# Bank-by-bank waits, the first zb and u tiles in turns, and mixed chunks placed between the next zb tiles, in a decoder layer on eight cores

## The chip, the cores and the metric

The kernel runs on the eight cores of one Trainium2 chip. Each core computes one of the eight batch elements, with no exchange between cores. The metric is device time in microseconds (us) of the slowest core.

## The reference, cut to what matters

For one batch element, x is 2048 x 1024. One input projection feeds a latent attention (branch A), a chunked spatial gating unit (branch B) and two merge gates. The change lies almost wholly in branch B:

```python
h = x @ w_in + b_in                      # columns: c_q, c_kv, k_pe, z_a, u, v, z_b, g_a, g_b
y_a = mla_attention(c_q, c_kv, k_pe, ...) * silu(z_a)
# branch B, width 512 = 8 groups of 64, chunks of 128 tokens
u = gelu(u)
v = layer_norm(gelu(v), sgu_ln_g, sgu_ln_b)
mixed = einsum('gts,bcsgd->bctgd', tril(w_s), v_chunks) + b_s
y_b = u * mixed * silu(z_b)
merged = sigmoid(g_a) * (y_a @ w_oa) + sigmoid(g_b) * (y_b @ w_ob)
x = layer_norm(alpha * x + merged @ w_out, ln_g, ln_b)
```

## The kernel before, in words

Every engine has its own instruction stream, written by hand, with waits on counting semaphores between them; the order within each stream is the order in the code. Weights are loaded by SyncE (SP) into two staging buffers, cast to bf16 by GpSimd (POOL, L455) and kept in a ring of five slots. PSUM is one tensor `ps` of eight banks of 512 f32. The input, transposed, lies in `xTb` in bf16; `project` (L596) makes one tile of 128 outputs by 512 tokens with eight matmuls of 128x512 (L599).

The stages, in TensorE's order (`tensor`, L593):

1. Latents, rotary tables, and per 512 tokens (`tc` 0 to 3) `queries` (L652) and `expand` (L678). `expand` makes four key tiles in banks `KBANK` = 0, 1, 4, 5 and four value tiles in banks 2, 3, 7, 6. Banks 0 and 1 also hold the rotary halves of the queries, which VectorE (DVE) reads at L1066 and counts in `v_qx`. ScalarE (ACT, L894, L898, L902) and DVE (L1072, L1075, L1079) empty the other tiles; `a_k`, `v_k`, `a_vv`, `v_vv`, `a_qn`, `v_qn` count them.
2. Row sums of the mixing weights: two matmuls into banks 0 and 1 (L714); DVE adds them into `bias2` (L1104, eight instructions, `v_b2`).
3. The v tiles: 16 tiles of 128 tokens, tile t in bank 2 + t % 6 (L724). Before the first one TensorE waits until every earlier tile is out of PSUM (L709 to L720). DVE adds the bias into `vt[t % 4]` (L1115, `v_v1`), ACT applies gelu (L924), DVE takes statistics (L1121, L1125, L1132) with POOL between (L525, L527), ACT writes the normalised tile `vn` (L929, `a_nv`). DVE's L1115 of tile t waits for ACT's L929 of tile t - 4, since there are four `vt` buffers.
4. For p = 0 to 3 (a pair of groups each): four zb tiles in banks 0 to 2 by turns (L736), four u tiles in banks 3 to 5 (L741), then four mixed chunks in banks 6 and 7 (L748, eight matmuls of 128x128 with 64 weight columns each). ACT empties zb with silu (L936, `a_zb`) and u with gelu (L942, `a_u`); each function change loads a table. POOL multiplies u by zb (L534, `g_uz`). DVE makes `mt` from a mixed chunk (L1141, `v_mix`) and then multiplies it by u into `ybT` (L1147, `v_yb`). There are two `ub` buffers and one `mt`, so ACT's L942 of tile n waits for L1147 of tile n - 2. TensorE's mixed chunk n waits for L1141 of chunk n - 2 (two banks).
5. The za tiles (L780), each followed by one maximum sweep of the attention (L763). It starts when `a_zb`, `a_u` and `v_mix` stand at 16 (L770 to L772). Then the attention, the merge and the output projection with its layer norm.

ACT's stream is: all of step 3, then for each p its zb tiles 0 to 3, then its u tiles 0 to 3, then the za tiles. DVE's is: row sums, v tiles, then for each p and tc L1141 and L1147 in turn, then the sweeps' maxima. POOL's is: v statistics with the casts of ring slots 0 to 4 between, then for each p four L534 with `cast_group(2p+5)` behind the first and `cast_group(2p+6)` behind the last.

Of the kernel before, what the change touches and what calls it, by code (L numbers as in the profile page):

```python
# [113 lines left out]
def build():  # L114
# [22 lines left out]
    with ExitStack() as st:  # L137
# [57 lines left out]
        ub = [tmpf[:, (4 + i) * 512:(5 + i) * 512] for i in range(2)]  # L195
        mt = tmpf[:, 3072:3584]
# [12 lines left out]
        za = ZA[:, :].rearrange("p (c n) -> p c n", c=4)  # L209

# [234 lines left out]
        def pool(e):  # L445
# [83 lines left out]
            for p in range(4):  # L529
                for tc in range(NT):  # L530
                    n = 4 * p + tc
                    w.wait_ge(a_zb, n + 1)
                    w.wait_ge(a_u, n + 1)
                    e.tensor_tensor(out=ub[n % 2], in0=ub[n % 2], in1=zb[tc], op=ALU.mult).then_inc(g_uz, 1)  # L534
                    if tc == 0:
                        cast_group(2 * p + 5)
                cast_group(2 * p + 6)
# [55 lines left out]
        def tensor(e):  # L593
# [84 lines left out]
            def expand(tc):  # L678
                w.wait_ge(g_cast, kv_in)
                for i in range(4):  # L680
                    if i < 2:
                        w.wait_ge(v_qx, 4 * tc + 2 * i + 2)
                    elif tc < 3:
                        w.wait_ge(a_r, 4 * (tc + 1) + 4 - i)
                    else:
                        w.wait_ge(a_k, 8 + i + 1)
                        w.wait_ge(v_k, 8 + i + 1)
                    e.matmul(ps[:, KBANK[i], :], lhsT=wkv[:, i * 128:(i + 1) * 128], rhs=ckvn[tc % 2], start=True,
                             stop=True).then_inc(p_ex, 1)
# [19 lines left out]
            w.wait_ge(a_k, 16)  # L709
            w.wait_ge(v_k, 16)  # L710
            w.wait_ge(v_qx, 16)
            w.wait_ge(g_const, 8)
            for b in range(2):
                e.matmul(ps[:, b, :], lhsT=onesb[:, :], rhs=wsb[:, b * 512:(b + 1) * 512], start=True,  # L714
                         stop=True).then_inc(p_b2, 1)
            w.wait_ge(g_cast, v_in)
            w.wait_ge(a_qn, 24)
            w.wait_ge(v_qn, 8)
            w.wait_ge(a_vv, 8)
            w.wait_ge(v_vv, 8)  # L720
            for t in range(16):
                w.wait_ge(v_v1, t - 5)
                for dk in range(8):
                    i = e.matmul(ps[:, 2 + t % 6, :], lhsT=xTb[:, dk, t * 128:(t + 1) * 128], rhs=wV[:, dk, :],  # L724
                                 start=dk == 0, stop=dk == 7)
                i.then_inc(p_v, 1)


            w.wait_ge(v_b2, 8)
            w.wait_ge(v_v1, 16)  # L730
            for p in range(4):
                w.wait_ge(g_cast, g_in[2 * p])
                for tc in range(NT):
                    n = 4 * p + tc
                    w.wait_ge(a_zb, n - 2)
                    project(ring(2 * p), tc, ps[:, n % 3, :]).then_inc(p_zb, 1)  # L736
                w.wait_ge(g_cast, g_in[2 * p + 1])
                for tc in range(NT):
                    n = 4 * p + tc
                    w.wait_ge(a_u, n - 2)  # L740
                    project(ring(2 * p + 1), tc, ps[:, 3 + n % 3, :]).then_inc(p_u, 1)  # L741
                w.wait_ge(a_nv, 16)
                for tc in range(NT):
                    w.wait_ge(v_mix, 4 * p + tc - 1)
# [109 lines left out]
        def scalar(e):  # L854
# [34 lines left out]
            def expanded_out(tc):  # L889
# [6 lines left out]
                for i in range(4):  # L896
                    w.wait_ge(p_ex, 8 * tc + i + 1)
                    e.activation(out=kT[0:64, 2 * i, ts(tc)], in_=ps[0:64, KBANK[i], :], func=AF.Copy, scale=1.0).then_inc(a_k, 1)  # L898
# [32 lines left out]
            for p in range(4):  # L931
# [6 lines left out]
                for tc in range(NT):  # L938
                    n = 4 * p + tc
                    w.wait_ge(p_u, n + 1)  # L940
                    w.wait_ge(v_yb, n - 1)
                    e.activation(out=ub[n % 2], in_=ps[:, 3 + n % 3, :], func=AF.Gelu_apprx_tanh, bias=bm[:, 8 + p:9 + p],  # L942
                                 scale=1.0).then_inc(a_u, 1)
# [46 lines left out]
        def vector(e):  # L990
# [77 lines left out]
            def expanded_out(tc):  # L1068
# [28 lines left out]


            w.wait_ge(p_b2, 2)
            w.wait_ge(g_const, 9)  # L1100
            for g in range(8):
                p = g // 2
                rows = slice((g % 2) * 64, (g % 2) * 64 + 64)
                e.scalar_tensor_tensor(out=bias2[rows, p, :], in0=ps[rows, g // 4, (g % 4) * 128:(g % 4 + 1) * 128],  # L1104
                                       scalar=sg_b[rows, p:p + 1], in1=bias2[rows, p, :], op0=ALU.mult,
                                       op1=ALU.add).then_inc(v_b2, 1)

            w.wait_ge(d_bv, 16)
            w.wait_ge(g_rot, 8)
            for s_ in range(19):  # L1110
                if s_ < 16:
# [3 lines left out]
                    e.tensor_tensor(out=vt[t % 4], in0=ps[:, 2 + t % 6, :], in1=bvb, op=ALU.add).then_inc(v_v1, 1)  # L1115
# [20 lines left out]
            for p in range(4):  # L1136
                for tc in range(NT):
                    n = 4 * p + tc
                    w.wait_ge(p_mix, n + 1)
                    w.wait_ge(v_yb, n)  # L1140
                    e.scalar_tensor_tensor(out=mt.rearrange("f (k t) -> f k t", k=4),  # L1141
                                           in0=ps[:, 6 + tc % 2, :].rearrange("f (k t) -> f k t", k=4), scalar=sg_g[:, p:p + 1],
                                           in1=bias2[:, p:p + 1, :].broadcast_to([128, 4, 128]), op0=ALU.mult,
                                           op1=ALU.add).then_inc(v_mix, 1)
                    w.wait_ge(g_uz, n + 1)
                    w.wait_ge(v_mix, n + 1)
                    e.tensor_tensor(out=ybT[:, p, ts(tc)], in0=mt, in1=ub[n % 2], op=ALU.mult).then_inc(v_yb, 1)  # L1147
# [183 lines left out]
```

## Time and profile before

| what | value |
|---|---|
| median of 2 runs | 752.44 us (751.93 to 752.95) |
| the profiled execution's own time | 753.3 us |
| its span, slowest core (core 4) | 751.6 us |
| spans of the eight cores | 746.5 to 751.6 us |
| mean granted TensorE clock, core 4 | 0.967 |
| TensorE busy | 644.5 us, 86% of the span |
| VectorE busy | 435.8 us, 58% |
| ScalarE busy | 381.7 us, 51% |
| GpSimd busy | 238.8 us, 32% |

The span runs from the first to the last instruction of the slowest core; the execution's own time is 1.7 us more. Times within the span are counted from its start. Busy shares are averages over stages with different limits. TensorE's clock has two levels here: granted 1.00 is 2.4 GHz and granted 0.50 is 1.2 GHz; a stretch with a value between them has some of both.

### The profile page before, as it was taken

To read this page: it belongs to the slowest core of one execution; us is meant where nothing else is said; L and a number is where in the kernel's file an instruction comes from. 1 tells how busy PE (TensorE), PEld (TensorE's weight loads), DVE (VectorE), ACT (ScalarE), POOL (GpSimd) and SP (SyncE) were. 2 spreads that over 40 slices of the span, in tenths; PEclk is the share of its full clock that TensorE was granted. 3 is DMA by queue.
4 is the path that set the end of the run, shared out by engine and by line. 5 is a ranking of instruction groups with operands and counts; after the bars stand their busy time and mean duration, and the time that the engine had idled before them with its cause. 6 is when DMAs were issued, how large, how long until landed. Compare 5 with 4: busy or idle time off the path is not lost.

```text
span 751.6 us, 11326 instructions; the slowest of 8 cores (746.5 to 751.6 us)
## 1 busy us (share of the span) xinstructions
PE 644.5 (86%) x3150; PEld 291.1 (39%) x3210; DVE 435.8 (58%) x668; ACT 381.7 (51%) x662; POOL 238.8 (32%) x245
## 2 busy tenths in 40 slices
PE   2899979688878977888888988979999999999991
PEld 0333324233433544444343443424444444444440
DVE  5555787724444569888887878801222222226997
ACT  0646673654442357777777777784222222222332
POOL 4573333434441123121111110012444444352343
PEclk9999998989997989999999999999999999999996
DMA  8962034202111000010000000000643343412533
GB/s 258 299 213 81 22 101 126 85 17 68 57 57 57 29 1 1 2 58 1 2 1 1 1 0 1 1 2 0 190 153 133 141 155 126 147 51 85 197 141 140
DMA packets 26636, 60.14 MB, mean 80 GB/s; under 512 B 3152, under 2 KB 14928, under 8 KB 26448
## 3 DMA queue, kind: packets, MB, share of 16 engines
q1 hardware_dynamic: 26144, 58.96, 23.8%
q8 instruction: 29, 0.48, 0.3%
q10 hardware_dynamic: 432, 0.45, 0.2%
q14 instruction: 31, 0.25, 0.1%
HBM read 48.85 MB, written 8.39 MB: 76 GB/s over the span
## 4 chain that ended last, share of the span: by engine, by line
PE 64%; DVE 11%; issue 10%; ACT 9%; DMA 2%; POOL 1%; SPq 1%; DVEq 0%; ACTq 0%; POOLq 0%
PE ps L599 27%; PE ps L798 8%; PE ps L763 7%; PE ps L811 5%; ACT tmp L960 4%; PE ps L837 4%; PE ps L833 4%; PE ps L849 2%; DVE xTb L1212 2%; PE ps L613 2%; DVE xTb L1197 2%; ACT tmp L966 2%; DMA qT<-w_lat 2%; DVE ZA L1115 1%; ACT ZA L929 1%
## 5 line engine op out<-in xcount | busy, mean ns | idle before, releaser
L599 PE MATMUL ps<-xTb,wbf 128*128 128x512 bf16 x874 | 204.3, 384 | 15.6 <-DVE ZA L1115 7.6
L960 ACT ACTIVATE tmp<-ps 128x512 bf16<-128x512 f32 (+1 forms) x320 | 159.4, 531 | 52.7 <-PE ps L798 23.9
L798 PE MATMUL ps<-qT,kT 97*128 97x512 bf16 (+1 forms) x320 | 112.3, 352 | 32.7 <-ACT tmp L960 27.9
L599 PEld LDWEIGHTS ps<-xTb,wbf 128*128 128x128 bf16 x896 | 87.6, 99 | 119.9 <-issue 20.0
L1159 DVE TENSOR_REDUCE mx<-ps 128x2 f32<-128x1024 f32 x96 | 115.1, 1218 | 17.0 <-PE ps L763 15.4
L811 PE MATMUL ps<-tmp,Vp 128*128 128x512 bf16 (+3 forms) x299 | 104.2, 350 | 0.1
L1183 DVE SCALAR_TENSOR_TENSOR Vp<-Vp,ps 128x512 f32<-128x512 f32 x32 | 22.0, 688 | 126.6 <-PE ps L837 126.6
L763 PE MATMUL ps<-kT,qT 96*128 96x512 bf16 (+2 forms) x320 | 90.3, 351 | 3.2 <-DVE mx L1159 3.0
L552 POOL TENSOR_TENSOR tmp<-tmp,ZA 128x512 f32<-128x512 f32 x16 | 20.2, 1264 | 205.5 <-ACT tmp L969 205.5
L1163 DVE TENSOR_REDUCE mx<-ps 128x1 f32<-128x128 f32 (+3 forms) x128 | 56.6, 485 | 34.6 <-PE ps L766 34.5
L798 PEld LDWEIGHTS ps<-qT,kT 97*128 97x128 bf16 x320 | 31.0, 97 | 101.8 <-issue 94.5
L564 POOL TENSOR_TENSOR kT<-Vp 128x512 bf16<-128x512 f32 x32 | 40.5, 1267 | 82.6 <-DVE Vp L1185 82.6
L976 ACT ACTIVATE Vp<-ps,bmh 128x512 f32<-128x512 f32 x32 | 22.0, 687 | 85.6 <-PE ps L599 85.6
L849 PE MATMUL ps<-qT,kT 128*128 128x512 bf16 x251 | 55.1, 379 | 2.0 <-DVE Vp L1185 1.7
L599 PE MATMUL ps<-xTb,YB 128*128 128x512 bf16 (+1 forms) x157 | 39.7, 406 | 15.3 <-POOL xTb L455 10.4
L455 POOL CAST wbf<-wst 128x1024 bf16<-128x1024 f32 x36 | 38.4, 1079 | 38.0 <-PE ps L599 33.7
L986 ACT ACTIVATE xTb<-xTb,small 128x1024 bf16<-128x1024 f32 x16 | 18.4, 1149 | 48.7 <-DVE small L1201 48.7
L811 PEld LDWEIGHTS ps<-tmp,Vp 128*128 128x128 bf16 x320 | 31.4, 98 | 23.5 <-issue 0.6
L979 ACT ACTIVATE Vp<-ps,bmh 128x512 f32<-128x512 f32 x32 | 22.0, 687 | 32.2 <-PE ps L599 32.2
L849 PEld LDWEIGHTS ps<-qT,kT 128*128 128x128 bf16 x256 | 25.0, 98 | 32.1 <-issue 2.2
L763 PEld LDWEIGHTS ps<-kT,qT 96*128 96x128 bf16 x320 | 29.2, 99 | 21.2 <-issue 8.2
L1141 DVE SCALAR_TENSOR_TENSOR tmp<-ps,col,bias 128x512 f32<-128x512 f32 x16 | 12.0, 751 | 40.5 <-PE ps L748 39.3
(132 smaller groups left out, 863.0 us busy)
## 6 DMA issues: line engine op xcount, KB each, us to landing
wst<-w_g SPq DMA_DIRECT2D x36, 512.0 KB, 4.4
out<-xTb SPq DMA_DIRECT2D x15, 512.0 KB, 2.6
wst<-w_o SPq DMA_DIRECT2D x8, 512.0 KB, 6.1
qT<-x SPq DMA_DIRECT2D x8, 512.0 KB, 4.9
wst<-xTc SPq DMA_DIRECT2D x6, 512.0 KB, 7.9
qT<-xTc SPq DMA_DIRECT2D x6, 512.0 KB, 10.0
kT<-xTc SPq DMA_DIRECT2D x4, 512.0 KB, 9.4
wst<-w_v SPq DMA_DIRECT2D x4, 512.0 KB, 5.7
```

What stands on the lines that cost most here:

```text
L455: e.tensor_copy(out=dst, in_=s_).then_inc(g_cast, 1)
L564: e.tensor_tensor(out=mg[:, m, ts(tc)], in0=TA[it % 3], in1=TB[it % 3], op=ALU.add).then_inc(g_add, 1)
L599: i = e.matmul(dst, lhsT=lhsT[:, dk, :], rhs=xTb[:, dk, ts(tc)], start=dk == 0, stop=dk == 7)
L763: j = e.matmul(ps[:, b + k, 0:wide], lhsT=qT[0:96, h, t * 128:(t + 1) * 128], rhs=kT[0:96, h, seg * 512:seg * 512 + wide], start=True, sto ...
L798: i = e.matmul(ps[:, slot % 2, c0:512], lhsT=kT[0:97, h, j * 128:(j + 1) * 128], rhs=qT[0:97, h, c * 512 + c0:(c + 1) * 512], start=True, ...
L811: e.matmul(ps[:, 2 + u % 2, c0:512], lhsT=V4[:, j, v0:v0 + 128], rhs=PT[slot % NP][:, c0:512], start=j == 0, stop=j == 4 * c + 3).then_inc ...
L833: e.matmul(ps[:, b + 2, :], lhsT=wab[:, p, :], rhs=ya(p, tc), start=p == 0, stop=p == 3)
L837: i = e.matmul(ps[:, b + 3, :], lhsT=wab[:, 4 + p, :], rhs=ybT[:, p, ts(tc)], start=p == 0, stop=p == 3)
L849: i = e.matmul(ps[:, b + half, :], lhsT=mg[:, kc, t * 128:(t + 1) * 128], rhs=wOut[:, kc, half * 512:(half + 1) * 512], start=kc == 0, sto ...
L960: e.activation(out=PT[slot % NP][:, c0:512], in_=ps[:, slot % 2, c0:512], func=AF.Exp, scale=QSCALE).then_inc(a_exp, 1)
L1159: e.tensor_reduce(out=mx[u % 2][:, 2 * i:2 * i + 2, seg], in_=ps[:, b:b + 2, :], axis=X, op=ALU.max).then_inc(v_max, 1)
L1163: e.tensor_reduce(out=mx[u % 2][:, 2 * i + k, seg:seg + 1], in_=ps[:, b + k, 0:128 * (2 * i + k + 1)], axis=X, op=ALU.max).then_inc(v_max, 1)
```

## The change

- `expand(3)` places its key tiles in banks 4, 5, 0, 1 instead of 0, 1, 4, 5, with the waits that belong to each bank.
- The wait for all of PSUM ahead of the v tiles goes. The v tiles use banks 4, 5, 7, 6, 2, 3 by turns (`VT`), and each of the first four waits for its own bank alone.
- The two row-sum matmuls move behind v tile 2, and DVE's eight row-sum instructions behind its L1115 of tile 2.
- zb tiles 0 and 1 no longer wait for the last v tile; zb 2, u 0, u 1 and u 2 wait for the last v tile in their own bank. For p = 0 TensorE's order is zb 0, 1, 2, u 0, 1, 2, zb 3, u 3. ACT's order stays.
- The mixed chunks of p are issued between the zb tiles of p + 1, one ahead of each; those of p = 3 stand at the end.
- `ub` has four buffers and `mt` two. DVE's order within p is L1141 of tile 0, then L1141 of tile n with L1147 of tile n - 1 behind it, then L1147 of tile 3.
- The two new `ub` and the new `mt` lie where `vt` lay, so ACT's u tiles wait for `a_nv` 16 and `g_rot` 8, and its za tiles of p = 2 for `v_yb` 16.

```diff
-        ub = [tmpf[:, (4 + i) * 512:(5 + i) * 512] for i in range(2)]
-        mt = tmpf[:, 3072:3584]
+        ub = [tmpf[:, (4 + i) * 512:(5 + i) * 512] for i in range(2)] + vt[1:3]
+        mt = [tmpf[:, 3072:3584], vt[0]]
...
+        def kbank(tc, i):
+            return ((4, 5, 0, 1) if tc == 3 else (0, 1, 4, 5))[i]
+        VT = (4, 5, 7, 6, 2, 3)
+        V_DONE = {b: max(t for t in range(16) if VT[t % 6] == b) + 1 for b in VT}
...
 # tensor: expand
                 for i in range(4):
-                    if i < 2:
-                        w.wait_ge(v_qx, 4 * tc + 2 * i + 2)
+                    if kbank(tc, i) < 2:
+                        w.wait_ge(v_qx, 4 * tc + 2 * kbank(tc, i) + 2)
                     elif tc < 3:
                         w.wait_ge(a_r, 4 * (tc + 1) + 4 - i)
                     else:
-                        w.wait_ge(a_k, 8 + i + 1)
-                        w.wait_ge(v_k, 8 + i + 1)
+                        w.wait_ge(a_k, 8 + i + 3)
+                        w.wait_ge(v_k, 8 + i + 3)
...
 # tensor: v tiles
-            w.wait_ge(a_k, 16)
-            w.wait_ge(v_k, 16)
-            w.wait_ge(v_qx, 16)
-            w.wait_ge(g_const, 8)
-            for b in range(2):
-                e.matmul(ps[:, b, :], lhsT=onesb[:, :], rhs=wsb[:, b * 512:(b + 1) * 512], ...).then_inc(p_b2, 1)
             w.wait_ge(g_cast, v_in)
-            w.wait_ge(a_qn, 24)
-            w.wait_ge(v_qn, 8)
-            w.wait_ge(a_vv, 8)
-            w.wait_ge(v_vv, 8)
             for t in range(16):
-                w.wait_ge(v_v1, t - 5)
+                b = VT[t % 6]
+                if t < 2:
+                    w.wait_ge(a_k, 12 + t + 1)
+                    w.wait_ge(v_k, 12 + t + 1)
+                elif t == 2:
+                    w.wait_ge(a_vv, 8)
+                elif t == 3:
+                    w.wait_ge(v_vv, 8)
+                else:
+                    w.wait_ge(v_v1, t - 5)
...
+                if t == 2:
+                    w.wait_ge(a_k, 16)
+                    w.wait_ge(v_k, 16)
+                    w.wait_ge(g_const, 8)
+                    for b in range(2):
+                        e.matmul(ps[:, b, :], lhsT=onesb[:, :], rhs=wsb[:, b * 512:(b + 1) * 512], ...).then_inc(p_b2, 1)
...
             w.wait_ge(v_b2, 8)
-            w.wait_ge(v_v1, 16)
             for p in range(4):
                 w.wait_ge(g_cast, g_in[2 * p])
...
+                w.wait_ge(g_cast, g_in[2 * p + 1])
+                for what, tc in (("zb", 0), ("zb", 1), ("zb", 2), ("u", 0), ("u", 1), ("u", 2), ("zb", 3), ("u", 3)) if p == 0 else (
+                        ("zb", 0), ("zb", 1), ("zb", 2), ("zb", 3), ("u", 0), ("u", 1), ("u", 2), ("u", 3)):
                     n = 4 * p + tc
+                    if what == "zb":
+                        if p:
+                            mixed(p - 1, tc)
+                        if n == 2:
+                            w.wait_ge(v_v1, V_DONE[2])
+                        w.wait_ge(a_zb, n - 2)
+                        project(ring(2 * p), tc, ps[:, n % 3, :]).then_inc(p_zb, 1)
+                    else:
+                        if n < 3:
+                            w.wait_ge(v_v1, V_DONE[3 + n])
+                        w.wait_ge(a_u, n - 2)
+                        project(ring(2 * p + 1), tc, ps[:, 3 + n % 3, :]).then_inc(p_u, 1)
+            for tc in range(NT):
+                mixed(3, tc)
...
 # scalar: u tiles; za tiles
-                    w.wait_ge(v_yb, n - 1)
-                    e.activation(out=ub[n % 2], ...)
+                    w.wait_ge(g_rot, 8)
+                    w.wait_ge(a_nv, 16)
+                    w.wait_ge(v_yb, n - 3)
+                    e.activation(out=ub[n % 4], ...)
...
+                    if p == 2:
+                        w.wait_ge(v_yb, 16)
...
 # vector: v tiles; mixed chunks
-            w.wait_ge(g_rot, 8)
             for s_ in range(19):
...
+                if s_ == 2:
+                    row_sums()
...
-                for tc in range(NT):
+                for tc in range(5):
                     n = 4 * p + tc
+                    if tc < 4:
+                        w.wait_ge(p_mix, n + 1)
+                        w.wait_ge(a_nv, 16)
+                        w.wait_ge(v_yb, n - 1)
+                        e.scalar_tensor_tensor(out=mt[n % 2], ...).then_inc(v_mix, 1)
+                    if tc >= 1:
+                        w.wait_ge(g_uz, n)
+                        w.wait_ge(v_mix, n)
+                        e.tensor_tensor(out=ybT[:, p, ts(tc - 1)], in0=mt[(n - 1) % 2], in1=ub[(n - 1) % 4],
+                                        op=ALU.mult).then_inc(v_yb, 1)
```

`mixed(p, tc)` is the loop of L745 to L751 as a function; it waits for `a_nv` 16, `v_v1` 16 and `v_mix` of 4p + tc - 1.

## Rows read from the trace of the kernel before

**Rows 1.** The page: busy time of TensorE

```profile
PE 644.5 (86%) x3150; PEld 291.1 (39%) x3210; DVE 435.8 (58%) x668; ACT 381.7 (51%) x662; POOL 238.8 (32%) x245
```

**Rows 2.** Windows, TensorE alone: us, busy (instructions), granted clock, DMA share, GB/s

```profile
143.90:228.30 84.40, 62.70 (x377) 0.93 0.15 45
```

**Rows 3.** Waits from 112 to 229 us: total us, times, longest

```profile
ACT tmp L942 <- DVE YB L1147: 27.1, 8, 4.7
...
PE ps L748 <- DVE tmp L1141: 8.3, 8, 1.2
```

**Rows 4.** Timeline of TensorE, 80 to 170 us: start, length, work, idle before

```profile
110.78 1.36 PE L693 MATMUL ps<-YB,tmp 128*128 128x512 bf16 x3 [0.23 <-DVE qT L1072]
113.32 1.01 PE L714 MATMUL ps<-wsb,onesb 128*128 128x512 bf16 x2 [1.18 <-DVE kT L1075]
114.91 28.96 PE L724 MATMUL ps<-YB,xTb 128*128 128x512 bf16 x125 [0.58 <-DVE Vp L1079]
151.48 15.83 PE L599 MATMUL ps<-xTb,wbf 128*128 128x512 bf16 x63 [7.60 <-DVE ZA L1115]
```

**Rows 5.** Timeline of VectorE, 113 to 128 us

```profile
114.44 3.03 DVE L1104 SCALAR_TENSOR_TENSOR bias<-ps,col,bias 64x128 f32<-64x128 f32 x8
118.08 0.69 DVE L1115 TENSOR_TENSOR ZA<-ps,ZA 128x512 f32<-128x512 f32 x1 [0.61 <-PE ps L724]
...
121.78 0.69 DVE L1115 TENSOR_TENSOR ZA<-ps,ZA 128x512 f32<-128x512 f32 x1
...
123.89 0.68 DVE L1115 TENSOR_TENSOR ZA<-ps,ZA 128x512 f32<-128x512 f32 x1
```

**Rows 6.** Timeline of ScalarE, 148.2 to 175 us

```profile
153.99 1.73 ACT L929 ACTIVATE ZA<-ZA,small 128x512 bf16<-128x512 f32 x2 [0.62 <-DVE small L1132]
155.73 1.28 ACT L936 ACT_TABLE_LOAD   x1
157.03 1.26 ACT L936 ACTIVATE tmp<-ps,col 128x512 f32<-128x512 f32 x2
```

**Rows 7.** Timeline of all engines, 160 to 232 us: p = 0 to p = 2

```profile
170.33 0.41 PE L748 MATMUL ps<-wsb,ZA 128*64 128x128 bf16 x8 [1.25 <-DVE tmp L1141]
...
170.91 13.76 PE L599 MATMUL ps<-xTb,wbf 128*128 128x512 bf16 x62 [0.16 <-issue]
...
188.09 13.99 PE L599 MATMUL ps<-xTb,wbf 128*128 128x512 bf16 x62
...
202.00 0.64 PE L748 MATMUL ps<-wsb,ZA 128*64 128x128 bf16 x16
```

**Rows 8.** The same timeline at the end of p = 3

```profile
219.41 0.64 PE L748 MATMUL ps<-wsb,ZA 128*64 128x128 bf16 x16
220.01 0.75 DVE L1141 SCALAR_TENSOR_TENSOR tmp<-ps,col,bias 128x512 f32<-128x512 f32 x1 [8.74 <-PE ps L748]
220.86 0.69 DVE L1147 TENSOR_TENSOR YB<-tmp 128x512 bf16<-128x512 f32 x1
...
225.21 1.26 POOL L534 TENSOR_TENSOR tmp<-tmp 128x512 f32<-128x512 f32 x1 [1.47 <-ACT tmp L942]
225.25 1.77 DVE L1147 TENSOR_TENSOR YB<-tmp 128x512 bf16<-128x512 f32 x1
...
227.12 0.75 DVE L1141 SCALAR_TENSOR_TENSOR tmp<-ps,col,bias 128x512 f32<-128x512 f32 x1
...
228.34 3.57 PE L599 MATMUL ps<-xTb,wbf 128*128 128x512 bf16 x8 [5.37 <-POOL wbf L455]
```

**Rows 9.** Windows of 1 us, TensorE alone, where the clock falls and rises

```profile
148.00:149.00 1.00, 0.00 (x0) 0.72 0.00 0
...
155.00:156.00 1.00, 1.00 (x6) 0.87 0.00 0
```

**Rows 10.** The same windows around the end of p = 3

```profile
223.00:224.00 1.00, 0.00 (x0) 0.77 0.00 0
...
233.00:234.00 1.00, 1.00 (x4) 0.61 0.00 0
```

More of the change, by code:

```diff
@@ L533, in pool @@
                     w.wait_ge(a_u, n + 1)
-                    e.tensor_tensor(out=ub[n % 2], in0=ub[n % 2], in1=zb[tc], op=ALU.mult).then_inc(g_uz, 1)
+                    e.tensor_tensor(out=ub[n % 4], in0=ub[n % 4], in1=zb[tc], op=ALU.mult).then_inc(g_uz, 1)
                     if tc == 0:
@@ L725, in tensor, with mixed @@
                                  start=dk == 0, stop=dk == 7)
                 i.then_inc(p_v, 1)
+                if t == 2:
[3 more added lines that the diff above has]
+                    for b in range(2):
+                        e.matmul(ps[:, b, :], lhsT=onesb[:, :], rhs=wsb[:, b * 512:(b + 1) * 512], start=True,
+                                 stop=True).then_inc(p_b2, 1)
+            def mixed(p, tc):
+                w.wait_ge(a_nv, 16)
+                w.wait_ge(v_v1, 16)
+                w.wait_ge(v_mix, 4 * p + tc - 1)
+                for k in range(4):
+                    for half in range(2):
+                        g = 2 * p + half
+                        i = e.matmul(ps[64 * half:64 * half + 64, 6 + tc % 2, k * 128:(k + 1) * 128],
+                                     lhsT=vn[:, 4 * tc + k, g * 64:(g + 1) * 64], rhs=wsb[:, g * 128:(g + 1) * 128],
+                                     start=True, stop=True)
+                i.then_inc(p_mix, 1)
@@ L897, in expanded_out @@
                     w.wait_ge(p_ex, 8 * tc + i + 1)
[L898 removed]
+                    e.activation(out=kT[0:64, 2 * i, ts(tc)], in_=ps[0:64, kbank(tc, i), :], func=AF.Copy, scale=1.0).then_inc(a_k, 1)
                 w.wait_ge(g_const, 9 if tc >= 2 else 0)
@@ L1074, in expanded_out @@
                     w.wait_ge(p_ex, 8 * tc + i + 1)
-                    e.tensor_copy(out=kT[0:64, 2 * i + 1, ts(tc)], in_=ps[64:128, KBANK[i], :]).then_inc(v_k, 1)
+                    e.tensor_copy(out=kT[0:64, 2 * i + 1, ts(tc)], in_=ps[64:128, kbank(tc, i), :]).then_inc(v_k, 1)
                 w.wait_ge(g_const, 9 if tc >= 2 else 0)
@@ L1096, in vector, with row_sums @@
             expanded_out(3)
[L1099 to L1106, printed above, removed]
+            def row_sums():
+                w.wait_ge(p_b2, 2)
+                w.wait_ge(g_const, 9)
+                for g in range(8):
+                    p = g // 2
+                    rows = slice((g % 2) * 64, (g % 2) * 64 + 64)
+                    e.scalar_tensor_tensor(out=bias2[rows, p, :], in0=ps[rows, g // 4, (g % 4) * 128:(g % 4 + 1) * 128],
+                                           scalar=sg_b[rows, p:p + 1], in1=bias2[rows, p, :], op0=ALU.mult,
+                                           op1=ALU.add).then_inc(v_b2, 1)
             w.wait_ge(d_bv, 16)
-            w.wait_ge(g_rot, 8)
             for s_ in range(19):
@@ L1114, in vector @@
                     w.wait_ge(a_nv, t - 3)
-                    e.tensor_tensor(out=vt[t % 4], in0=ps[:, 2 + t % 6, :], in1=bvb, op=ALU.add).then_inc(v_v1, 1)
+                    e.tensor_tensor(out=vt[t % 4], in0=ps[:, VT[t % 6], :], in1=bvb, op=ALU.add).then_inc(v_v1, 1)
+                if s_ == 2:
+                    row_sums()
                 if 1 <= s_ < 17:
@@ L1136, in vector @@
             for p in range(4):
-                for tc in range(NT):
+                for tc in range(5):
                     n = 4 * p + tc
[L1139 to L1147, printed above, removed]
+                    if tc < 4:
+                        w.wait_ge(p_mix, n + 1)
+                        w.wait_ge(a_nv, 16)
+                        w.wait_ge(v_yb, n - 1)
+                        e.scalar_tensor_tensor(out=mt[n % 2].rearrange("f (k t) -> f k t", k=4),
+                                               in0=ps[:, 6 + tc % 2, :].rearrange("f (k t) -> f k t", k=4),
+                                               scalar=sg_g[:, p:p + 1], in1=bias2[:, p:p + 1, :].broadcast_to([128, 4, 128]),
+                                               op0=ALU.mult, op1=ALU.add).then_inc(v_mix, 1)
+                    if tc >= 1:
[3 more added lines that the diff above has]
+                                        op=ALU.mult).then_inc(v_yb, 1)
             for s_ in plan:
```

27 lines of the change are left out of this document (4 added, 23 removed).

## The prediction

> **What bounds the kernel now.** I read the page first: TensorE is busy 86% of the span, far ahead of every other engine [rows 1], so the question is where it stands still. The granted clock and busy share by windows came next. From the end of the v tiles to the first za tile (143.90 to 228.30 us) it is busy for 62.70 of 84.40 us [rows 2]; that stretch is all that the change rearranges, with the 3 us ahead of the v tiles. The list of waits then says what stops it there: ScalarE's u tiles wait 27.1 us for VectorE's L1147, and TensorE's mixed chunks 8.3 us for L1141, eight waits up to 1.2 us each [rows 3]. The timelines give the places. TensorE stands 7.60 us until 151.48, the last v tile being out of PSUM [rows 4]. Between u tile 3 of one p and zb tile 0 of the next it does only mixed chunks, and 5.37 us pass with nothing ahead of the first za tile at 228.34 [rows 8]. From there on the program is the same, so I ask only when the first za tile starts. The rest is carried over as a block of 753.3 - 228.34 = 525.0 us of the profiled execution's own time.
>
> **Start of the v tiles.** The last value tiles of `expand(3)` start at 110.78 and take 1.36 us; the row sums' matmuls come at 113.32 and v tile 0 at 114.91 [rows 4]. With the waits per bank, v tile 0 can follow the value tiles at about 112.1, 2.8 us earlier. That gain is not handed on. Before, DVE's 3.03 us of row sums lay under v tile 0 (114.44 to 117.5, L1115 of tile 0 at 118.08) [rows 5]. Now they stand between its L1115 of tile 2 and the statistics of tile 1. L1115 of tile 2 was at 121.78 and that of tile 3 at 123.89 [rows 5]; now tile 2 comes at 121.78 - 2.8 = 119.0 and tile 3 at 123.89 - 2.8 + 3.03 = 124.1. From tile 4 on each L1115 waits for ScalarE's work on tile t - 4, a ring that the change leaves alone. So ScalarE ends the v tiles at 155.72 [rows 6] + 0.2 = 155.9. Bounds: -0.6 if the clock comes back within v tile 0 and shortens it, +0.6 if the row-sum matmuls (1.01 us) come late as well.
>
> **zb and u of p = 0.** TensorE ended the v tiles at 114.91 + 28.96 = 143.87 [rows 4], now at about 141.7 (2.8 earlier, some 0.6 for the row sums' matmuls between). It then projects six tiles at once, 13.9/8 = 1.74 us each [rows 7], until 152.1; the tiles' banks are free well before. But nothing empties them: ScalarE has all its v work ahead of zb 0. Its load ends at 157.2, zb 0 at 157.85 (1.28 and 0.63 us) [rows 6]. Only then may TensorE start zb 3, at about 158.0 after 5.9 us of standing. The clock fell 4.5 us into the old stand (0.72 in the microsecond 148 to 149, after work ended at 143.87) and was back only in 155 to 156, 3.7 us after 151.48 [rows 9]. So zb 3 runs at 1.2 GHz, 3.45 us, to 161.4. ScalarE: zb 3 to 162.2, gelu load to 163.5, u 0 to 164.15. u 3 waits for that and starts at 164.3, again at the low clock, since 2.8 us of standing lie between: to 167.7. After 228.34 the clock took until 233 to 234 [rows 10], 5.4 us, so I charge the first tiles of p = 1 another 0.85 us. (If the clock were back for u 3, 1.7 + 0.85 us less.) The eighth tile ended before at 151.48 + 15.83 = 167.3 [rows 4], a little earlier; the six early tiles buy nothing by themselves. What goes is the mixed group behind them: p = 1 starts at 167.7 instead of 170.91 [rows 7].
>
> Those rows show a low clock after standing. The Trainium skill, "TensorE: Matmul & The Clock Gate", section "Part 1: The HAM clock gate", says that the lower clock is the default and that only sustained activity lifts it. It speaks against this change, which sends six tiles ahead and then leaves two single tiles between stands. By that rule zb 3 and u 3 both run low, which is the sum above; without it the first za tile comes 4.3 us earlier. The trace of before agrees with it (0.72 and 0.77 within 5 us of work ending).
>
> **p = 1 to 3.** Eight tiles take 13.91 us (188.09 to 202.00) [rows 7]. A mixed chunk between two zb tiles is not in the trace. From below, 0.22 us: the second of the two chunks that stand together, 16 matmuls in 0.64 us. From above, a chunk by itself: 170.33 to the next tile at 170.91, 0.58 us [rows 7]. I take 0.30, nearer the run without a wait, since the bank and `v_mix` are due 2 us ahead: DVE needs 0.75 + 0.69 us per chunk [rows 8] and the tile between is 1.74. Three times 13.91 + 1.2 = 45.3. Before, 170.91 to 219.41 was 48.5. Cover: ScalarE has 2 x 1.28 + 8 x 0.63 = 7.6 us of work in 15.1, POOL four times 1.27 and two casts; u tile n waits for L1147 of tile n - 4, done in the first half of the phase. If that cover went, ScalarE's old waits of 2 to 4.7 us would return. The moved wait for both ring slots finds both cast. u 15 ends at 167.7 + 0.85 + 45.3 = 213.85.
>
> **The tail.** Before, 219.41 to 228.34, 8.9 us [rows 8]. Now only two buffers of `mt` and two banks limit it. Counting from u 15's end: L1141 of chunk 12 at 0.6 (as 219.41 to 220.01), of 13 at 1.35, L1147 of 12 at 2.1 to 2.95, with POOL's last product beside it, L1141 of 14 to 3.7, L1147 of 13 to 4.6 behind POOL's cast, L1141 of 15 at 4.7 to 5.45, then 0.45 us to TensorE as before (227.12 + 0.75 to 228.34): 5.9 us. From below 4.9 (all L1147 at 0.69). From above 8.1: two of them at 1.77, as beside POOL's L534 at 225.21 [rows 8]. TensorE is without work for over 3 us here, so za starts at the low clock as before.
>
> The 1.77 beside 0.69 is a wait, not slower work. The Trainium skill, "SBUF — State Buffer", section "SBUF: two separate sides", says that a VectorE instruction with both inputs in SBUF and a GpSimd one lock each other out for a whole instruction. By it in full the tail is the 8.1; by the rows' average overlap the 5.9.
>
> **The sum.** First za tile at 213.85 + 5.9 = 219.75 instead of 228.34: 8.6 us gained, of which 2.4 from the group behind p = 0 (3.2 less 0.85), 3.2 from those behind p = 1 and 2, 3.0 from the tail. 753.3 - 8.6 = 744.7. The profiled execution is 0.9 above the median of the runs shown (752.44), so 743.8 us, 1.1% below. A measurement of this kernel can tell 2% or more from no change; this is inside.
>
> **Rivals.**
> - A, the v chain moves too. If the row sums find DVE idle (they fill its waits for tile 1's gelu) the 2.8 us hold to the end: 743.8 - 3.0 = 740.8. For it: DVE waits 0.61 us ahead of L1115 of tile 0. Against: L1115 of tile 2 shows no wait ahead of it [rows 5]. Chance 0.12.
> - B, the kind clock: zb 3 (1.7), u 3 (1.7), p = 1 (0.85) and za (2.7, half of 5.4) at 2.4 GHz: 743.8 - 7.0 = 736.8. For it: over the whole stretch the granted clock is 0.93 [rows 2], so it is low for 12 us only. Against: it fell in both long stands [rows 9, 10]. Chance 0.08.
> - C, dear chunks and a long tail: 12 x 0.28 + 2.2 = 5.6 more, 749.4. The change then gives less than half of what I expect. Chance 0.13.
> - D, the wait goes along with the chunk. Each of 12 chunks stands between zb tiles; if each still waited 1.25 us for L1141 and took 0.41 (as at 170.33), the zb tiles would queue behind it: 12 x (1.66 - 0.30) = 16.3, 760.1 us, slower than before. It decides from 8.6/12 + 0.30 = 1.0 us per chunk. Against: only work of DVE that the tile between covers. Chance 0.03.
> - Mine, 743.8, own range 740.5 to 747. Chance 0.64.
>
> Range: C to just under A takes in the bounds of chunk and tail: 738.5 to 748.5. Under 737.4 (2% faster) lie B's better part, 0.06. Over 767.5 lies only a D with DVE locked out as well: 0.01. Within 2%: 0.93.
>
> **What would show it.** The v tiles start near 112, yet ScalarE's last L929 stays within 1 us of 155.7; TensorE stands some 6 us ahead of zb 3 and nearly 3 ahead of u 3, both at granted 0.5; 15.1 us from zb 0 to zb 0 of the next p, no wait at the chunks; under 6.5 us from u 15 to the first za tile; everything behind it shifted and otherwise the same. Wrong it is if the last L929 moves by over 1 us, if a chunk waits for DVE, or if the attention's length changes by over 2 us.

## The result, and the profile after

| | before | after |
|---|---|---|
| median of the runs | 752.79 us (10 runs) | 748.48 us (11 runs) |
| ratio, 95% interval | | 0.9945 [0.9931, 0.9959] |
| the profiled execution's own time | 753.3 us | 746.71 us |
| its span, slowest core | 751.6 us (core 4) | 745.0 us (core 3) |

The change makes the kernel 0.55% faster, 4.1 us; I had forecast 8.6 us. The forecast of 743.8 us stands against 748.48, outside my own range of 740.5 to 747 and at the upper edge of the wide one (738.5 to 748.5). One execution of the kernel after was disturbed (826.87 us), and such executions are left out of the ratios and of the means over executions below.

Two things lie between the 4.1 us and the profiles that I read from here on. The profiled execution of the kernel after (746.71 us) is faster than each of the others (747.26 to 751.06), so the two profiled executions differ by 6.6 us. And the cores differ more in the kernel after. Over its eleven executions the mean core's span is 743.2 us and the slowest core's 746.8; over the 27 of the kernel before that ran beside the first experiments they are 749.1 and 751.5. So the mean core gained 5.9 us, and the slowest, which the metric counts, 4.7.

In the kernel after the lines are shifted: 606 is `project`, 748 the mixed chunks, 729 the v tiles, 1142 the bias of the v tiles, 952 the last step of a v tile, 959, 967 and 975 ScalarE's zb, u and za, 786 the sweeps, 821 the attention's scores, 834 its value products, 872 the output projection.

The timeline of TensorE in the kernel after, core 3, from the v tiles to p = 1 (start, length, work, idle before it):

```profile
111.49 5.81 PE L729 MATMUL ps<-YB,xTb 128*128 128x512 bf16 x24
117.14 0.59 PE L737 MATMUL ps<-wsb,onesb 128*128 128x512 bf16 x2
117.57 22.61 PE L729 MATMUL ps<-YB,xTb 128*128 128x512 bf16 x104
140.01 10.52 PE L606 MATMUL ps<-xTb,wbf 128*128 128x512 bf16 x48
156.45 3.57 PE L606 MATMUL ps<-xTb,wbf 128*128 128x512 bf16 x8 [5.92 <-ACT tmp L959]
162.95 2.95 PE L606 MATMUL ps<-xTb,wbf 128*128 128x512 bf16 x8 [2.93 <-ACT tmp L967]
165.83 0.64 PE L748 MATMUL ps<-wsb,ZA 128*64 128x128 bf16 x8
```

The v tiles follow the value tiles at once. Behind them six zb and u tiles run in one piece (48 matmuls, 10.52 us). Then come the two stands (stretches in which TensorE has no instruction that it may run) of the forecast, 5.92 us ahead of zb 3 and 2.93 ahead of u 3, and zb 3 takes 3.57 us. The windows of 4 us show the clock of these tiles (length, busy, granted clock, DMA):

```profile
152.00:156.00 4.00, 0.00 (x0) 0.67 0.01 2
156.00:160.00 4.00, 3.55 (x8) 0.50 0.00 0
160.00:164.00 4.00, 1.07 (x6) 0.93 0.00 0
164.00:168.00 4.00, 4.00 (x20) 0.62 0.44 112
```

All of zb 3 runs at 0.50. From 160 to 164 us the clock is back for most of the time (0.93); it falls again under u 3 and holds the first tiles of p = 1 down. The forecast drew on the Trainium skill, "TensorE: Matmul & The Clock Gate", section "Part 1: The HAM clock gate", which says that the lower clock is the default and only sustained activity lifts it, and so had zb 3 and u 3 both at the lower clock. For zb 3 the trace agrees; for u 3 only in part: it takes 2.95 us on this core where I had 3.45.

The same timeline in p = 2 and at the end of p = 3:

```profile
181.96 0.41 PE L748 MATMUL ps<-wsb,ZA 128*64 128x128 bf16 x8
182.31 1.90 PE L606 MATMUL ps<-xTb,wbf 128*128 128x512 bf16 x8
...
197.57 0.41 PE L748 MATMUL ps<-wsb,ZA 128*64 128x128 bf16 x8
...
213.19 0.64 PE L748 MATMUL ps<-wsb,ZA 128*64 128x128 bf16 x16
214.68 0.41 PE L748 MATMUL ps<-wsb,ZA 128*64 128x128 bf16 x8 [0.85 <-DVE tmp L1172]
215.34 0.41 PE L748 MATMUL ps<-wsb,ZA 128*64 128x128 bf16 x8 [0.25 <-DVE ZA L1172]
219.58 3.57 PE L606 MATMUL ps<-xTb,wbf 128*128 128x512 bf16 x8 [3.82 <-DVE ZA L1172]
```

No chunk waits between zb tiles. A phase takes 197.57 - 181.96 = 15.61 us, so a chunk costs (15.61 - 13.91)/4 = 0.43 us. The tail is 219.58 - 213.19 = 6.4 us instead of 8.9 [rows 8]. VectorE's part of it:

```profile
213.78 0.75 DVE L1172 SCALAR_TENSOR_TENSOR tmp<-ps,col,bias 128x512 f32<-128x512 f32 x1 [7.13 <-PE ps L748]
...
215.11 1.70 DVE L1179 TENSOR_TENSOR YB<-tmp 128x512 bf16<-128x512 f32 x1
...
217.58 0.68 DVE L1179 TENSOR_TENSOR YB<-ZA,tmp 128x512 bf16<-128x512 f32 x1
```

One of the products takes 1.70 us beside GpSimd's, the others 0.68: one long wait, where the forecast had two short ones.

The row sums, once under v tile 0 [rows 5], now stand in the chain (VectorE, core 3):

```profile
117.65 0.69 DVE L1142 TENSOR_TENSOR ZA<-ps,ZA 128x512 f32<-128x512 f32 x1
118.25 3.01 DVE L1132 SCALAR_TENSOR_TENSOR bias<-ps,col,bias 64x128 f32<-64x128 f32 x8
121.30 0.69 DVE L1150 BATCH_NORM_STATS2 small<-ZA 128x6 f32<-128x512 f32 x1
```

The first za tile thus starts at 219.58 where I had 219.75, and yet the gain is half. Part of that agreement is luck: this core began its last query tile 2.2 us earlier than core 4 of before. So from here on I compare means over the eight cores, stage by stage. I cut each profile at the start of the last matmul of the query tiles, of the last L929/L952, 3 us ahead of the first sweep (about the first za tile), at the first score tile, the last value product, 1.5 us ahead of the first output tile, and 2 us behind the start of the last output matmul; in parentheses stands the time at the lower granted clock, twice (1 - granted) times the length, added up over windows of 4 us.

```
kernel            v           zb, u       za          attention   merge  output
before            48.2 (11.6) 74.5 ( 6.9) 37.6 (4.2)  242.2 (4.6) 167.5  58.5 (0.2)
before, again     47.8 ( 9.9) 74.7 ( 7.0) 37.3 (3.6)  242.0 (3.8) 167.5  58.5 (0.3)
after             48.0 ( 3.9) 66.8 (13.1) 38.2 (5.4)  243.4 (8.7) 167.9  59.4 (1.8)
v_only            48.2 (12.8) 75.0 ( 7.2) 37.5 (4.0)  241.8 (5.5) 167.5  58.5 (0.4)
ve                47.7 ( 3.4) 76.3 (20.0) 37.1 (3.1)  241.6 (5.1) 167.5  58.5 (0.1)
m_only            48.4 (10.7) 66.0 ( 2.7) 37.1 (2.8)  241.8 (2.6) 167.9  59.2 (1.3)
vm                47.8 (12.7) 65.9 ( 2.3) 37.0 (2.5)  241.8 (2.6) 167.9  59.2 (1.3)
warm_p0           48.1 ( 3.4) 63.2 ( 1.6) 37.8 (4.4)  242.4 (5.0) 167.9  59.0 (1.0)
warm_late_after   47.9 ( 3.7) 67.0 (13.8) 37.9 (4.7)  241.7 (3.0) 167.9  58.5 (0.3)
warm_late_before  48.2 (10.1) 74.5 ( 6.8) 37.7 (4.4)  241.5 (2.1) 167.8  58.5 (0.4)
shift12           47.9 ( 3.9) 69.3 (12.5) 37.0 (2.4)  241.2 (0.9) 167.9  58.7 (0.4)
warm_tail         48.2 ( 4.4) 65.2 (11.4) 37.0 (0.0)  241.3 (0.8) 167.9  59.2 (1.5)
warm_all          47.7 ( 2.6) 61.6 ( 0.0) 37.0 (0.0)  241.3 (1.7) 167.9  58.5 (0.2)
vm_spread         45.8 (10.1) 65.8 ( 2.7) 37.4 (3.4)  242.5 (5.1) 167.9  59.4 (1.8)
spread_warm       46.3 ( 3.9) 63.0 ( 0.0) 37.0 (0.0)  241.7 (3.0) 167.9  58.6 (0.1)
best              46.0 ( 3.4) 61.6 ( 0.0) 37.0 (0.0)  241.2 (0.9) 167.9  58.5 (0.1)
```

Up to the first za tile the change gains 7.8 us against the first profile of before and 8.5 against the second. Behind it, in stages whose code is the same, it loses 0.75 in za, 1.3 in the attention, 0.4 in the merge and 0.9 in the output: 3.3 us, nearly half of the gain. The attention is not longer by some new wait; it comes in steps with the lower clock. In the profile of the kernel after every core has at least 6.4 us of it there; in the two profiles of before eight cores of sixteen have none and take 241.0 us. The opening of the attention shows it. The kernel after, core 3:

```profile
258.00:262.00 4.00, 2.54 (x13) 0.65 0.01 0
262.00:266.00 4.00, 4.00 (x22) 0.50 0.00 0
```

and the kernel `vm` below, core 0, in the same part of the stage:

```profile
256.00:260.00 4.00, 2.46 (x19) 1.00 0.01 0
260.00:264.00 4.00, 3.50 (x26) 1.00 0.00 0
```

TensorE stands about as long in both (some 1.5 us each of the first four), but in one the clock falls and in the other it doesn't.

The output stage shows the same. At its opening the kernel after, core 3, and the kernel before, core 4:

```profile
672.00:676.00 4.00, 4.00 (x13) 0.57 0.01 4
```

```profile
680.00:684.00 4.00, 3.95 (x19) 1.00 0.01 4
```

### The profile page after: what moved, and what is told of

Read it like the earlier page. It is cut to its first block, busy times and chain, and to the rows that moved or that the text cites. A ratio compares the mean times of both kernels' runs of the same rounds, so it can differ in the third digit from the quotient of the medians.

```text
span 745.0 us, 11393 instructions; the slowest of 8 cores (741.6 to 745.0 us)
## 1 busy us (share of the span) xinstructions
PE 651.2 (87%) x3210; PEld 290.9 (39%) x3210; DVE 425.3 (57%) x668; ACT 382.6 (51%) x662; POOL 236.7 (32%) x245
## 4 chain that ended last, share of the span: by engine, by line
PE 67%; issue 9%; DVE 9%; ACT 9%; DMA 3%; POOL 1%; SPq 1%; DVEq 0%; ACTq 0%; POOLq 0%
PE ps L606 28%; PE ps L821 8%; PE ps L786 7%; PE ps L834 5%; ACT tmp L987 4%; PE ps L860 4%; PE ps L856 4%; PE ps L872 3%; DVE xTb L1245 2%; PE ps L620 2%; DVE xTb L1230 2%; PE ps L729 2%; DMA qT<-w_lat 2%; ACT tmp L993 2%; ACT ZA L952 1%
## 5 line engine op out<-in xcount | busy, mean ns | idle before, releaser
L606 PE MATMUL ps<-xTb,wbf 128*128 128x512 bf16 x896 | 209.2, 386 | 13.9 <-ACT tmp L959 5.9
L834 PE MATMUL ps<-tmp,Vp 128*128 128x512 bf16 (+1 forms) x320 | 112.2, 352 | 0.1
L872 PE MATMUL ps<-qT,kT 128*128 128x512 bf16 x256 | 57.1, 387 | 2.1 <-DVE Vp L1218 2.1
L1210 DVE COPY tmp<-ps 64x512 f32<-64x512 f32 x32 | 21.9, 683 | 20.8 <-PE ps L834 20.3
```

What stands on the lines that cost most here:

```text
L606: i = e.matmul(dst, lhsT=lhsT[:, dk, :], rhs=xTb[:, dk, ts(tc)], start=dk == 0, stop=dk == 7)
L834: e.matmul(ps[:, 2 + u % 2, c0:512], lhsT=V4[:, j, v0:v0 + 128], rhs=PT[slot % NP][:, c0:512], start=j == 0, stop=j == 4 * c + 3).then_inc ...
L872: i = e.matmul(ps[:, b + half, :], lhsT=mg[:, kc, t * 128:(t + 1) * 128], rhs=wOut[:, kc, half * 512:(half + 1) * 512], start=kc == 0, sto ...
```

## The experiments

Ratios are to the kernel before on the same chip, with 95% intervals; the profiles' means stand in the table above.

**Which part gains.** First a control, then the change in parts. `v_only` has the v part alone, `ve` also the early tiles, `m_only` only the mixed chunks with their buffers.

> The kernel before, unchanged, as a control of how its cores differ from execution to execution. Theory 1 (clock by chance): the stages behind the first za tile vary by core with the time that TensorE spends at the lower granted clock there, in both kernels alike; so in this second profile the attention shows cores with 0 us and cores with 7 to 13 us of it, not the same cores as in the first profile, and the output stage shows some cores with about 3.4 us of it and 1.7 us longer (56.7 instead of 55.0). Theory 2 (the change costs later stages something): this profile looks like the first one of before, four of eight cores with none in the attention, none in the output stage. Time: ratio 1.000, within 0.002.

Measured: 0.9995 [0.9987, 1.0004]. Attention 241.0 to 243.6 us by core, four cores with no low clock in it: the spread between cores is the clock's, as theory 1 says. But the output stage shows none, on any of sixteen cores (the 0.2 and 0.3 us of the table lie behind the last output matmul), where the kernel after has 3.0 to 4.2 us on four of eight. So it isn't chance alone: how often a stage is hit depends on the kernel. Neither theory stood as I had put it.

> The change's v part alone (banks of expand and of the v tiles, row sums behind v tile 2); zb, u and mixed chunks in the order and with the buffers of before. As predicted: v tile 0 starts some 2.8 us earlier, the last L929 stays within 0.6 us, time within 0.5 us of before, ratio 0.999 to 1.001. Rival A (the row sums hide in DVE's waits): the last L929 and the time 2.8 us earlier, ratio 0.996.

```diff
 # from the kernel after: chunks, buffers as before, and for p = 0
+            w.wait_ge(v_v1, 16)
-                for what, tc in (("zb", 0), ("zb", 1), ("zb", 2), ("u", 0), ("u", 1), ("u", 2), ("zb", 3), ("u", 3)) if p == 0 else (
+                for what, tc in (
```

Measured: 0.9976 [0.9967, 0.9985]. The v stage is 48.2 us as before, so rival A fell; the time is 1.8 us less all the same, more than the 0.1% expected. The profile shows too little of it, being of the slowest of this kernel's ten executions (752.63 us, the others 750.95 to 752.08): its mean core has a span of 748.7 us, that of all ten 747.8, and before 749.1. What it does show lies in the attention. A core with 0, 6.8 or 10.2 us at the lower clock takes 240.2, 242.0 to 242.3 or 243.1 us there, and in the two profiles of before 241.0, 242.7 to 242.9 or 243.6 to 243.7. `ve` below is as short at the same clock, and no other kernel is. Why is not settled.

> v part and the six early zb and u tiles, but mixed chunks and buffers as before. As predicted: u 3 of p = 0 ends at about 167.7 instead of 167.3 and the lower clock carries on into what follows; 0 to 1.2 us slower than v_only, ratio to before 1.000 to 1.002. Rival: the early tiles are worth their TensorE time (six tiles, up to 10 us, less the wait for ScalarE): 2 us or more faster than v_only.

```diff
 # from the kernel after
-                        if p:
-                            mixed(p - 1, tc)
...
-            for tc in range(NT):
-                mixed(3, tc)
+                for tc in range(NT):
+                    mixed(p, tc)
```

Measured: 1.0011 [0.9997, 1.0026], 2.6 us slower than `v_only`, more than the 1.2 expected: the early tiles cost. The stage has 20.0 us at the lower clock instead of 7.2.

> Mixed chunks between the next zb tiles with four ub and two mt buffers; v part as before, natural order of zb and u, first zb tile behind the last v tile. If the whole gain is the mixed chunks' and the tail's: p = 1 starts at 167.3, the first za tile at 167.3 + 45.4 + 6.4 = 219.1, 9.2 us before that of before and no later than with the whole change; time at least as good as the whole change's (ratio 0.9945 or lower, 0.990 if nothing is given back later). Theory 2 (later stages pay for the moved buffers): first za tile at 219.1 but ratio 0.9945 again, with every core's attention 1 us longer. Rival (the early tiles or the v part carry a share): first za tile 2 us or more later than 219.6.

```diff
 # from the kernel after: the v part as before, and
+            w.wait_ge(v_v1, 16)
-                for what, tc in (("zb", 0), ("zb", 1), ("zb", 2), ("u", 0), ("u", 1), ("u", 2), ("zb", 3), ("u", 3)) if p == 0 else (
+                for what, tc in (
```

Measured: 0.9899 [0.9884, 0.9915], 3.5 us better than the whole change. The first za tile comes at the same time (219.8 us on the mean core, 219.7 with the whole change); the difference lies all behind it, in za 37.1 and attention 241.8. Theory 2 fell: the buffers are moved here too.

**Early tiles or v part?** `vm` is the whole change but for the early tiles.

> The whole change but for the early tiles: zb and u of p = 0 in the natural order behind the last v tile. It tells whether the 3.5 us that the whole change is slower than mixed chunks alone come from the early tiles or from the v part. Early tiles to blame (they leave two stands at the lower clock, 13 us of it against 2.7): ratio 0.990, za stage near 37.1 us. v part to blame: 0.9945, za stage at 38.2 us.

Measured: 0.9886 [0.9872, 0.9901], za 37.0. The early tiles are to blame, for 0.9945 - 0.9886 = 0.6%, 4.4 us. TensorE's timeline in `vm`, core 3:

```profile
149.09 15.74 PE L606 MATMUL ps<-xTb,wbf 128*128 128x512 bf16 x64 [10.03 <-DVE ZA L1142]
164.76 0.41 PE L748 MATMUL ps<-wsb,ZA 128*64 128x128 bf16 x8
```

It stands 10.03 us and then does all eight tiles in one piece. Counted from the start of the last L952, p = 1 begins after 12.5 us on the mean core, and after 12.5 us in the kernel after too: the six early tiles gain nothing. What they cost comes later, in the first tiles of p = 1 and in the stages behind.

**The clock by itself.** Matmuls of no use are put where TensorE stands, into a bank that is free, with operands that are there:

```diff
+            def warm(n, bank):
+                for k in range(n):
+                    e.matmul(ps[:, bank, :], lhsT=onesb[:, :], rhs=wsb[:, 0:512], start=True, stop=True)
 # warm_late
+            w.wait_ge(a_za, 13)
+            warm(8, 0)
             w.wait_ge(a_za, 16)
...
                     i.then_inc(p_s, 1)
+                    if slot == 1:
+                        warm(6, 2)
...
+            w.wait_ge(a_m, 62)
+            w.wait_ge(v_m, 62)
+            warm(10, 0)
 # warm_p0
+                        if n == 3:       # behind zb 3
+                            warm(10, 7)
...
+                        if n == 2:       # behind u 2
+                            w.wait_ge(v_v1, 16)
+                            warm(24, 7)
```

> The changed kernel with 24 matmuls of no use added where TensorE stands late: 8 ahead of the attention, 6 behind its second score tile, 10 ahead of the output projection (their results are overwritten). Theory clock (what is given back behind the first za tile is TensorE's lower clock, set off by these stands): attention 241.0 us on nearly all cores instead of 242.8 to 244.7, output stage 58.5 instead of up to 60.2; 2.5 to 3.5 us faster than the changed kernel, ratio to before 0.990 to 0.991. Theory buffers (moved buffers or order lengthen the attention whatever the clock): attention stays at 243.4 us on average, ratio 0.9945 or higher by the added work.

> The same 24 added matmuls in the kernel before. Theory clock: only the cores with 7 to 10 us at the lower clock in the attention gain 2 to 2.7 us; since the slowest of eight cores is mostly one of those, 1 to 2.5 us faster, ratio 0.997 to 0.9985. Theory buffers: as much added work as time, 1.000 to 1.002.

Measured: 0.9901 [0.9876, 0.9925] for the kernel after and 0.9985 [0.9973, 0.9998] for the one before. In the first the attention goes from 243.4 to 241.7 us and the output to 58.5: adding 24 matmuls makes it 3.3 us faster. The attention's lower clock is halved, not gone, as I had expected: seven of eight cores keep 3.4 us of it. Both times lie in the ranges of the clock theory.

> The changed kernel with 24 matmuls of no use behind u 2 and 10 behind zb 3 of p = 0, so that TensorE does not stand ahead of zb 3 and u 3. My price of those two low-clock tiles was 1.7 + 1.7 + 0.85 = 4.3 us: first za tile at a mean of 215.5 instead of 219.7, 0 to 1 us of lower clock between v tiles and tail, ratio 0.989 or lower. Rival (the tiles hang on ScalarE, not on the clock): first za tile under 1.5 us earlier.

Measured: 0.9876 [0.9858, 0.9893]. TensorE in this kernel, core 5:

```profile
150.03 5.34 PE L605 MATMUL ps<-wsb,onesb 128*128 128x512 bf16 x24
156.11 1.89 PE L610 MATMUL ps<-xTb,wbf 128*128 128x512 bf16 x8 [0.73 <-ACT tmp L968]
157.83 2.32 PE L605 MATMUL ps<-wsb,onesb 128*128 128x512 bf16 x10
160.92 1.89 PE L610 MATMUL ps<-xTb,wbf 128*128 128x512 bf16 x8 [0.77 <-ACT tmp L976]
```

zb 3 now ends 1.9 us after its start instead of 3.57. The zb and u stage is 3.6 us shorter (63.2 for 66.8); my price was 4.3. So the first za tile comes at a mean of 216.6 us and not at the 215.5 expected.

**Does the place against the clock decide?** If so, pure delay can help.

> The changed kernel with 12 matmuls of no use (2.6 us) ahead of zb tile 0 of p = 2, where TensorE is the bound and its clock is full. If what the later stages lose hangs on where their stands fall against the clock's falls and rises, moving everything by 2.6 us moves them to the other pattern, that of the kernels without early tiles: za stage 37.1 instead of 38.2 us, attention 241 to 242 instead of 243.4, output stage 58.5 on most cores, so 2.6 us of added work cost under 1 us: ratio to before 0.992 to 0.996. If the later stages are long for another reason, the added 2.6 us come on top: ratio 0.998.

```diff
                         w.wait_ge(a_zb, n - 2)
+                        if n == 8:
+                            warm(12, n % 3)
```

Measured: 0.9935 [0.9918, 0.9951]. Work of 2.6 us was added where TensorE is the bound (the stage grew by 2.5), and the time did not grow (over six executions the mean core's span is 743.7 us, 743.2 in the kernel after): za went from 38.2 to 37.0 and the attention from 243.4 to 241.2; seven of eight cores have no low clock there. Core 1 of this kernel:

```profile
258.00:262.00 4.00, 1.40 (x9) 1.00 0.01 0
262.00:266.00 4.00, 3.82 (x31) 1.00 0.00 0
```

> The changed kernel with useless matmuls (3 and 16) only in the tail, between and behind the last mixed chunks; the low-clock tiles of p = 0 stay. If the tail's stand alone sets the pattern of what follows: za stage 37.0 us with none of it at the lower clock (38.2 with 5.4 before), attention 241 to 242 us, output stage 58.5: ratio to before 0.990. If the early tiles' low-clock stretch reaches the later stages by itself: attention stays at 243.4 us, only the za stage gains, ratio 0.993.

```diff
             for tc in range(NT):
                 mixed(3, tc)
+                if tc == 1:
+                    w.wait_ge(a_zb, 14)
+                    warm(3, 1)
+            warm(16, 1)
```

Measured: 0.99 [0.9775, 1.0025], too wide for the time to decide anything. The profile says more: 11.4 us of low clock stay in p = 0, but za has none and the attention 0.8 us instead of 8.7 (241.3 us; seven of eight cores at 241). So the early tiles' low clock does not reach the attention by itself. Whether the filled stand does it, or only the shift that comes with it (the first za tile is some 1.7 us shorter, and `shift12` moved the later stages by 2.6), this run can't tell.

**All stands, and the row sums.**

> The changed kernel with useless matmuls in every stand from p = 0 on: those of the first two such kernels, and 3 and 16 more between and behind the last mixed chunks. Clock theory: first za tile at 216.6 on average, za stage 35.5 to 36 us (its 5.4 us at the lower clock gone, 2.7 us less), attention 241.0, output 58.5: the mean core 9 us under that of the changed kernel, ratio to before 0.981 to 0.984. Rival (the added matmuls end after the wait that they fill and cost what they win): 0.988 or higher.

Measured: 0.9808 [0.979, 0.9826]. The za stage is 37.0 us, not the 35.5 to 36 expected: 1.6 us of what the tail's matmuls gain (`warm_tail`, 65.2 for 66.8) falls ahead of my cut, since the first za tile itself is shorter. The added matmuls behind the last chunk and the first za tile here, core 3:

```profile
212.88 3.63 PE L605 MATMUL ps<-wsb,onesb 128*128 128x512 bf16 x16
216.77 1.89 PE L610 MATMUL ps<-xTb,wbf 128*128 128x512 bf16 x8 [0.27 <-issue]
```

> The whole change but for the early tiles (ratio 0.9886), and DVE's eight row-sum instructions one by one behind its L1142 of v tiles 4 to 11, in gaps where it waits for ScalarE, instead of all behind tile 2. If the row sums in the chain are what kept the earlier v tiles from paying, the last L952 moves up by 2.5 to 3 us and the time with it: ratio 0.985. If the v chain is set by something else, no change: 0.9886.

```diff
-                if s_ == 2:
-                    row_sums()
+                if 4 <= s_ < 12:
+                    row_sum(s_ - 4)
```

Measured: 0.9857 [0.9841, 0.9872], 2.2 us better than `vm`; the v stage is 45.8 us instead of 47.8. VectorE, core 5: each row sum (L1132) stands behind L1142, and the next L1142 waits 0.18 us here for ScalarE, where it waited 0.43 to 0.50 us in `vm`.

```profile
126.35 0.69 DVE L1142 TENSOR_TENSOR ZA<-ps,ZA 128x512 f32<-128x512 f32 x1
126.96 0.33 DVE L1132 SCALAR_TENSOR_TENSOR bias<-ps,col,bias 64x128 f32<-64x128 f32 x1
...
128.57 0.69 DVE L1142 TENSOR_TENSOR ZA<-ps,ZA 128x512 f32<-128x512 f32 x1 [0.18 <-ACT ZA L952]
```

> The kernel with useless matmuls in every stand, and the row sums spread: both gains together, ratio 0.977 to 0.981, the best version of these. In p = 0 the stand is 2.8 us shorter, so 13 of the 24 matmuls there may now delay zb 3 by up to 2.8 us; then no better than without the spread, 0.982.

Measured: 0.9805 [0.9787, 0.9822], no better than `warm_all`: the v stage won 1.4 us and the zb and u stage lost 1.4 (63.0 for 61.6), the overrun of the 24 matmuls that the expectation allowed for.

> Row sums spread and useless matmuls in every stand, with 15 and 8 instead of 24 and 10 in p = 0, so that they end before ScalarE's zb 0 does. The stage from the last L952 to the first za tile 61.6 us as without the spread (63.0 with 24), first za tile at 213.3 on average, ratio to before 0.978 to 0.979, 1.4 us under the version with 24.

Measured: 0.9765 [0.9737, 0.9794]. The stage is 61.6 us again. The mean core's span in the profile is 732.4 us, 743.5 in the kernel after. This version beats both kernels.

## Why the prediction missed

- **Start of the v tiles: right.** On the mean core v tile 0 starts 5.4 us behind the last query tile and 8.3 and 8.0 us in the two profiles of before, so 2.8 us earlier as forecast (that core 3 has it at 111.49 says less, its queries being 2.2 us earlier), and the v stage takes 48.0 us on the mean core against 48.2 and 47.8. `vm_spread` shows the reason given to be the right one: with the row sums in VectorE's waits the stage is 2.0 us shorter. Rival A fell.
- **p = 0: right in mechanism.** Stands of 5.92 and 2.93 us against 5.9 and 2.8, zb 3 wholly at the lower clock, u 3 in part. `warm_p0` measured the price at 3.6 us, I had 4.3.
- **The chunk was mis-sized:** 0.43 us instead of 0.30, over twelve chunks 1.6 us. It lay within my bounds; the nearer row was the single chunk, not the pair. The tail was 6.4 instead of 5.9. That the mean core still gained 7.8 to 8.5 us up to the first za tile is in part luck of the core that I read. From the first projection of p = 1 to the end of u 15 the kernel before takes 49.4 us on its mean core and 48.5 on core 4: four of its cores, core 4 not among them, have the lower clock in the first tiles of p = 3, behind the short stands at the mixed chunks. Cores 1 and 4 of before:

```profile
204.00:208.00 4.00, 4.00 (x16) 0.61 0.01 2
```

```profile
204.00:208.00 4.00, 2.80 (x19) 1.00 0.08 34
```

- **The step that failed** is in the first paragraph: "The rest is carried over as a block of 753.3 - 228.34 = 525.0 us". That block isn't constant: it is 746.71 - 219.58 = 527.1 us in the kernel after, and 3.3 us longer by the stages of the mean core. Its stands ahead of za, at the start of the attention and ahead of the output cost up to 1.4, 3.7 and 1.7 us by core, according to where they fall against the clock's falls and rises, and the change put them where they cost more. Between the two slowest cores (4 before, 3 after) the 2.1 us are 1.7 in the output and 0.4 in the merge, for core 4 of before already had a long attention (243.6 us). `warm_late_after` shows that the clock is the carrier, `shift12` that the place decides: its stands ahead of za and in the attention are as long as in the kernel after, and the clock falls less often. I had the two bounds in my hands: the profile of before has attentions of 241.0 and 243.6 us on cores beside each other. I looked at one core.
- **Rival D fell:** no chunk between zb tiles waits. Rival B did not come, but its price for the clock was about right: I had 7.0 us, and filling the same stands in `warm_all` takes 5.2 from the zb and u stage and 1.2 from za, 6.4 in all. With the later stands filled too it is 1.4% below the kernel after. Rival C gives nearly the measured time, by another way.
- The early tiles, of which I wrote that they "buy nothing by themselves", cost: without them the kernel is 4.4 us faster (`vm`).

Not settled: why `v_only` is 1.8 us faster and shorter in the attention at the same clock, and the merge stage's 0.4 us in every kernel with the interleaved chunks. In the latter TensorE stands 2.07 us ahead of the output projection instead of 1.71, and only such kernels show the lower clock in the output stage; that the one causes the other was not tried.

## What to carry to other kernels

Work moved ahead of a wait that stays is worth nothing, and where it splits one long run of matmuls into a run and two single tiles it costs the clock; keep the tiles in one piece behind the wait. Price the unchanged rest of a kernel with the spread between its cores, not with one core's number, when TensorE stands in it. And where a stand can't be removed, a counted number of matmuls without use that ends before the wait does was worth 1.4% here; once the row sums had moved, too many (24 for 15) gave 1.4 us back.

## What I had not expected of the hardware

A kernel with 2.6 us more work on its bounding engine took the same time (0.9935 [0.9918, 0.9951] beside 0.9945 [0.9931, 0.9959]), and 24 added matmuls made one 3.3 us faster. The lower clock recurs in steps from core to core (attention 241.0 with 0 us of it, 242.8 with 6.8, 243.7 with 9.9 us), and a shift of 2.6 us far ahead changes it: in the profile of the kernel after all eight cores are hit in the attention, in that of `shift12` one. That the pattern is carried from stage to stage by the work that TensorE bounds is my reading; no run separates it.
